# Query normalisation moved to ScalarE and into the softmax scale, with a new placing of the late modulation pieces in a hybrid decoder layer on one core

### What does this kernel compute?

```python
mod = jax.nn.silu(c) @ w_ada + b_ada              # (1, 6 * 2048): shift1, scale1, gate1, shift2, scale2, gate2
h = _modulate(_rms_norm(x, norm1_g), shift1, scale1)
proj = h @ w_in
rq, rk, rv, rg, dq, dk, dv, iq, ik, iw = split(proj)
...
dq = _rms_norm(dq, q_norm_g) * (HEAD_DIM ** -0.5)     # per head of 128
dk = _rms_norm(dk, k_norm_g)
y_dsa = _dsa_attention(dq, dk, dv, iq, ik, iw) * dsa_beta   # top-k mask, softmax(q k^T), times v
y_ret = jax.nn.silu(rg) * (ro * ret_beta)
x = x + gate1 * (jnp.concatenate([y_ret, y_dsa], axis=-1) @ w_out)
h = _modulate(_rms_norm(x, norm2_g), shift2, scale2)
return x + gate2 * (jnp.square(jax.nn.relu(h @ w_mlp1)) @ w_mlp2)
```

### What does the change do?

- ScalarE squares the queries and sums them (16 activations in each group, at r = 7 to 10), and GpSimd takes the root at r = 13 where it was 8. The queries are transposed without their norm. ScalarE, not VectorE, takes the transposed queries out of PSUM, times the gain. The norm's factor enters as the scale of the softmax's exponential and in the factor of the negated maximum.
- The modulation pieces start at chunk 16 where they started at 20, leave 12 slots free (six of them among the top-k slots), and end at chunk 89 where they ended at 106. In a slot they come after the rest of VectorE's work, not ahead of it. They add into two accumulators in turn. All odd pieces use a second row buffer.
- The attention result is split into `h[:, 0:8]` from chunk 105 on, where it was `h[:, 8:16]` after chunk 107. The retention result takes `h[:, 8:16]`.
- The last retention head is transposed inside the first chunk of the second half of the output projection (after its sixth product), where it stood ahead of that chunk.
- The value tile of a group is no longer copied, and the first projection's modulation rows (`first_rows`) are taken one chunk later in each round.

```diff
-Q_ADA = 20
-ADA_FREE = [q for q in range(Q_ADA, Q_WO) if q < Q_LOOP or (q - Q_LOOP) % PER_GQ not in (23, 24, 31, 32)]
+Q_ADA = 16
 ADA_SUMS = 16
-ADA_SLOTS = [ADA_FREE[5 * n:5 * n + 5] for n in range(ADA_SUMS)]
 ADA_PIECES = 4 * ADA_SUMS
-ADA_AT = [q for slots in ADA_SLOTS for q in slots[:4]]
-ADA_EARLY, ADA_LATE = range(1, 14, 2), range(15, 54, 2)
+ADA_REST = (32, 35, 38, 41, 44, 47, 51, 52, 59, 60, 91, 92)
+ADA_AT = [q for q in range(Q_ADA, Q_WO) if q not in ADA_REST][:ADA_PIECES]
+ADA_SUM_AT = [next(q for q in range(ADA_AT[4 * n + 3] + 2, Q_WO) if (q - Q_LOOP) % PER_GQ not in (11, 24, 28, 31, 36))
+              for n in range(ADA_SUMS)]
+ADA_EARLY = [n for n in range(ADA_PIECES) if n % 2 and ADA_AT[n] < Q_LOOP + Q_TURN_AT - 1]
+ADA_LATE = [n for n in range(ADA_PIECES) if n % 2 and Q_LOOP + Q_TURN_AT - 1 <= ADA_AT[n] < Q_LOOP + PER_GQ + 23]
...
+    ada_acc = [part_rows, at("ada_acc1", RC + 2048, [P, L])]
...
                 act.activation(prob[:, at_:at_ + span(i)], prob[:, at_:at_ + span(i)], ACT.Exp,
-                                   bias=mx[:, 4 + i:5 + i], accum_out=sums[:, i:i + 1]).then_inc(exp_done, 1)
+                                   scale=q_rstd(hd % PER_KV)[:, i:i + 1], bias=mx[:, 4 + i:5 + i],
+                                   accum_out=sums[:, i:i + 1]).then_inc(exp_done, 1)
...
+            def square_q(g, tb):
+
+                if tb == 0 and g > 0:
+                    act.wait_ge(logits_ready, PER_KV * g)
+                act.wait_ge(proj_free, 8 + 16 * g + tb + 1)
+                need(act, q_squared, 16 * g + 4 * tb)
+                for j in range(PER_KV):
+                    act.activation(junk[:, P * j:P * j + P], nat[:, tb, P * j:P * j + P], ACT.Square,
+                                   accum_out=ms[:, 4 * tb + j:4 * tb + j + 1]).then_inc(q_squared, 1)
+
+            def take_qT(g):
+
+                if g == 0:
+                    act.wait_ge(ada_added, ADA_EARLY[-1] + 1)
+                for j in range(PER_KV):
+                    act.wait_ge(q_turned, 4 * g + j + 1)
+                    act.activation(qT[:, j, :], pa[:, j, :], ACT.Copy, scale=q_gain[:, 0:1]).then_inc(qT_ready, 1)
...
-                if q == Q_WO - 1:
-                    act.wait_ge(chunk_used, Q_WO)
+                if q == Q_WO - 3:
+                    act.wait_ge(chunk_used, Q_WO - 4)
                     act.wait_ge(y_ready, HEADS)
                     for t in range(HEADS):
-                        act.activation(h[:, 8 + t, HI, :], y_raw[:, t, :], ACT.Copy).then_inc(yd_hi, 1)
+                        act.activation(h[:, t, HI, :], y_raw[:, t, :], ACT.Copy).then_inc(yd_hi, 1)
...
-            def square_q(g):
-
-                dve.wait_ge(proj_free, 8 + 16 * g + 4)
-                mean_square(lambda i: nat[:, i // 4, P * (i % 4):P * (i % 4) + P], 16, P)
-
-            def scale_q(g, blocks):
-                dve.wait_ge(rstd_ready, 4 + g)
-                for tb in blocks:
-                    n3 = nat[:, tb, :].rearrange("p (h d) -> p h d", h=4)
-                    dve.tensor_tensor(n3, n3, ms[:, 4 * tb:4 * tb + 4].unsqueeze(2).to_broadcast([P, 4, P]),
-                                      ALU.mult).then_inc(q_ready, 1)
...
+            def mean_q(g):
+
+                dve.wait_ge(q_squared, 16 * g + 16)
+                dve.tensor_scalar(ms[:], ms[:], 1.0 / P, EPS, ALU.mult, ALU.add).then_inc(ms_ready, 1)
...
+                acc = ada_acc[n // 4 % 2]
                 if n % 4 == 0:
-                    dve.wait_ge(mod_summed, 4 + n // 4)
+                    dve.wait_ge(mod_summed, max(4, 3 + n // 4))
...
+                    if last_head is not None and kk == 5:
+                        ret_back(last_head)
...
-                        for t in ((0, 1, 2, 3), (4, 5), (6, 7), ())[s]:
+                        for t in ((), (0, 1, 2, 3), (4, 5), (6, 7))[s]:
                             first_rows(cc, t)
...
             def q_transposes(g):
-                pe.wait_ge(q_ready, 4 * g + 4)
+                pe.wait_ge(proj_free, 8 + 16 * g + 4)
```

More of the change, by code:

```diff
@@ L162, in build @@
     w_idx = small("w_idx", NB, IDX_HEADS)
+    q_gain = small("q_gain", 8)
     RC = RB + 4352 + 2048
     part_rows = at("part_rows", RC, [P, L])
+    ada_acc = [part_rows, at("ada_acc1", RC + 2048, [P, L])]
     ada_rows = [at("ada_rows0", RC + 4096, [P, 4, 512]), at("ada_rows1", XR + 24576, [P, 4, 512]),
@@ L176, in build @@
     ikT = at("ikT", RC + 30720, [P, L])
-    v_cur = at("v_cur", RC + 32768, [P, NB, P])
     rstd1 = at("rstd1", RC + 32768, [P, L])
@@ L243, in build @@
     idx_added = sem("idx_added")
-    q_ready, q_turned, qT_ready = sem("q_ready"), sem("q_turned"), sem("qT_ready")
+    q_squared, q_turned, qT_ready = sem("q_squared"), sem("q_turned"), sem("qT_ready")
     rg_exp, stage_ready = sem("rg_exp"), sem("stage_ready")
@@ L325, in items_at, with q_rstd @@
         return range(sum(INDEX_ITEMS[:m]), sum(INDEX_ITEMS[:m + 1])) if 0 <= m < len(INDEX_ITEMS) else ()
+    def q_rstd(j):
+        return ms[:].rearrange("p (b h) -> p h b", b=NB)[:, j, :]
     def ada_pieces_at(q):
@@ L331, in ada_sum_at @@
     def ada_sum_at(q):
-        return [n for n, slots in enumerate(ADA_SLOTS) if q == slots[4]]
+        return [n for n, at_ in enumerate(ADA_SUM_AT) if at_ == q]
     def ada_buffer(n):
@@ L362, in ada_piece @@
                     sp.wait_ge(xT_stored, 16)
+                    sp.wait_ge(t_ready, KT)
                 if n == ADA_LATE[0]:
@@ L459, in _ @@
             sp.dma_start(xT_dram, resid[:]).then_inc(xT_stored, 16)
+            ada_piece(1)
             for u in range(U_IQ, U_MLP):
                 load_unit(u)
-                if u == U_IQ:
-                    ada_piece(1)
                 for q in range(4 * (u - 2), 4 * (u - 1)):
@@ L573, in slot @@
                     g, r = divmod(q - Q_LOOP, PER_GQ)
+                    if r in (7, 8, 9, 10):
+                        square_q(g, r - 7)
+                    if r == Q_TURN_AT:
+                        take_qT(g)
                     if r in LOGITS_AT:
@@ L577, in slot @@
                         take_pT(4 * g + TURNS_AT.index(r))
-                if q == Q_WO - 1:
-                    act.wait_ge(chunk_used, Q_WO)
+                if q == Q_WO - 3:
+                    act.wait_ge(chunk_used, Q_WO - 4)
                     act.wait_ge(y_ready, HEADS)
                     for t in range(HEADS):
-                        act.activation(h[:, 8 + t, HI, :], y_raw[:, t, :], ACT.Copy).then_inc(yd_hi, 1)
+                        act.activation(h[:, t, HI, :], y_raw[:, t, :], ACT.Copy).then_inc(yd_hi, 1)
+                if q == Q_WO - 1:
                     gate_exp(0)
@@ L596, in retention_hi @@
                 act.wait_ge(z_turned, k + 1)
-                act.activation(h[:, k, HI, :], pa[:, 0, :], ACT.Copy,
+                act.activation(h[:, 8 + k, HI, :], pa[:, 0, :], ACT.Copy,
                                scale=vec[:, V_RB + k:V_RB + k + 1]).then_inc(yr_hi, 1)
@@ L707, in slot @@
                     root(ms[:, 0:NB], ms[:, 0:NB], NB)
-                if Q_LOOP <= q < Q_WO and (q - Q_LOOP) % PER_GQ == 8:
+                if Q_LOOP <= q < Q_WO and (q - Q_LOOP) % PER_GQ == 13:
                     root(ms[:], ms[:], 16)
@@ L741, in _ @@
             dve.tensor_copy(vec[:, 0:V_ROWS], pa[:, 1, 0:V_ROWS]).then_inc(rows_taken, 1)
+            dve.wait_ge(rows_taken, 2)
+            own.step(dve.tensor_scalar(q_gain[:, 0:1], vec[:, V_QG:V_QG + 1], float(P) ** -0.5, None, ALU.mult))
             dve.wait_ge(silu_exp, 1)
@@ L947, in masked_logits @@
                 own.wait()
-                dve.tensor_scalar(mx[:, 4:8], mx[:, 0:4], -1.0, None, ALU.mult).then_inc(logits_ready, 1)
+                g, j = divmod(hd, PER_KV)
+                dve.wait_ge(rstd_ready, 4 + g)
+                dve.scalar_tensor_tensor(mx[:, 4:8], mx[:, 0:4], -1.0, q_rstd(j), ALU.mult,
+                                         ALU.mult).then_inc(logits_ready, 1)
             def normalise(hd):
@@ L971, in ada_add @@
                     if n % 4 == 0 and i == 0:
-                        last = dve.tensor_scalar(part_rows[:], ada_rows[b][:, i, :], c_col, None, ALU.mult)
+                        last = dve.tensor_scalar(acc[:], ada_rows[b][:, i, :], c_col, None, ALU.mult)
                     else:
-                        last = dve.scalar_tensor_tensor(part_rows[:], ada_rows[b][:, i, :], c_col, part_rows[:],
-                                                        ALU.mult, ALU.add)
+                        last = dve.scalar_tensor_tensor(acc[:], ada_rows[b][:, i, :], c_col, acc[:], ALU.mult, ALU.add)
                     if i < 3:
@@ L983, in _ @@
                     take_mod(n)
-                for n in ada_pieces_at(q):
-                    ada_add(n)
                 if q == Q_SMALL - 1:
@@ L1001, in _ @@
                     g, r = divmod(q - Q_LOOP, PER_GQ)
[L1002 to L1007, removed]
+                    if r == 12:
+                        mean_q(g)
```

(30 more changed lines are left out.)

### What does the profiler show before the change?

How to read it: one execution, slowest core, us unless ns; L and a number is a source line. 1 busy time by engine, 2 the same in 40 slices (tenths; PEclk the granted TensorE clock), 3 DMA queues, 4 the chain that set the end, 5 groups by cost and what they waited for, 6 DMA issues and landing times.

```text
span 2488.5 us, 26878 instructions
## 1 busy us (share of the span) xinstructions
PE 2395.3 (96%) x10926; PEld 1939.8 (78%) x10926; DVE 1007.3 (40%) x1430; ACT 624.2 (25%) x822; POOL 974.6 (39%) x414
## 2 busy tenths in 40 slices
PE   6999978999999899989999999999999999999999
PEld 3687667788877787878888888888888888888887
DVE  2226899767766576752122112122031131221121
ACT  4222311222222222232122122122231221221231
POOL 1333233334433233434444444444444444444442
PEclk8989989999999899989999999999999999999999
DMA  9954444557655642322332232332223322223331
GB/s 379 350 203 152 169 154 163 208 186 253 241 179 174 213 136 73 102 68 102 102 102 85 86 99 101 101 101 85 90 95 101 101 101 94 87 89 101 102 119 51
DMA packets 183650, 342.16 MB, mean 137 GB/s; under 512 B 4337, under 2 KB 31124, under 8 KB 182804
## 3 DMA queue, kind: packets, MB, share of 16 engines
q1 hardware_dynamic: 174944, 336.77, 39.6%
q10 hardware_dynamic: 8628, 4.28, 0.6%
HBM read 324.26 MB, written 16.78 MB: 137 GB/s over the span
## 4 chain that ended last, share of the span: by engine, by line
PE 83%; DVE 10%; DMA 4%; issue 1%; ACT 1%; SPq 0%; POOL 0%; ACTq 0%; DVEq 0%
PE pj L1160 48%; PE pa L1160 30%; DVE part_rows L974 4%; DMA ada_first<-w_ada_in 2%; DMA ada_rows<-w_ada_in 1%; DVE score L890 1%; DVE m L889 1%; PE pa L1230 1%; PE pa L1164 1%; DVE sq L1136 1%; DMA resid<-xT_dram 1%; PE pa L1349 1%; PE pa L1383 1%; PE pa L1224 0%; DVE junk L820 0%
## 5 line engine op out<-in xcount | busy, mean ns | idle before, releaser
L692 POOL TENSOR_TENSOR w_lo<-raw,w_hi 128x1024 fp32r<-128x1024 f32 (+1 forms) x396 | 955.6, 2414 | 1448.5 <-ACT w_hi L486 1448.4
L486 ACT ACTIVATE w_hi<-raw 128x1024 fp32r<-128x1024 f32 (+1 forms) x396 | 417.2, 1054 | 1626.7 <-PE pj L1160 1053.1
L1160 PE MATMUL pj<-h,w_hi 128*128 128x512 f32 x1664 | 523.0, 396 | 4.2 <-DVE h L785 2.5
L1160 PE MATMUL pj<-w_hi,h 128*128 128x512 f32 (+1 forms) x1536 | 484.6, 392 | 10.4 <-DVE rot L930 10.4
L1160 PEld LDWEIGHTS pj<-h,w_hi 128*128 128x128 f32 x1664 | 314.3, 191 | 75.5 <-issue 10.6
L1136 DVE TENSOR_TENSOR sq<-relu 128x512 f32<-128x512 f32 x64 | 160.5, 2508 | 516.6 <-ACT relu L648 516.6
L1160 PE MATMUL pa<-h,w_hi 128*128 128x512 f32 x1152 | 358.6, 393 | 0.0
L1160 PEld LDWEIGHTS pj<-w_hi,h 128*128 128x128 f32 x1536 | 290.2, 192 | 85.8 <-DVE rot L930 14.0
L1160 PE MATMUL pj<-h,w_lo 128*128 128x512 f32 x832 | 327.1, 393 | 0.0
L1160 PE MATMUL pj<-mid,w_hi 128*128 128x512 f32 x1024 | 317.8, 391 | 5.6 <-DVE mid L1140 5.6
L1160 PE MATMUL pa<-mid,w_hi 128*128 128x512 f32 x1024 | 316.2, 390 | 0.0
(11 more groups left out here) (160 smaller groups left out, 1504.6 us busy)
## 6 DMA issues: line engine op xcount, KB each, us to landing
raw<-w_mlp_in SPq DMA_DIRECT2D x64, 2048.0 KB, 8.5
ada_rows<-w_ada_in SPq DMA_DIRECT2D x64, 1024.0 KB, 5.1
raw<-w_in_in SPq DMA_DIRECT2D x22, 2048.0 KB, 8.3
ada_first<-w_ada_in SPq DMA_DIRECT2D x32, 1024.0 KB, 11.7
raw<-w_out_in SPq DMA_DIRECT2D x8, 2048.0 KB, 8.0
ret<-ret_dram SPq DMA_DIRECT2D x32, 256.0 KB, 4.0
raw<-w_in_in SPq DMA_DIRECT2D x4, 1792.0 KB, 14.4
x_nat<-x_in SPq DMA_DIRECT2D x4, 1024.0 KB, 11.0
```

The source lines that it names most:

```text
L486: act.activation(split_chunk(w_hi, u, j), raw_chunk(u, j), ACT.Copy).then_inc(hi_done, 1)
L692: pool.tensor_tensor(split_chunk(w_lo, u, j), raw_chunk(u, j), split_chunk(w_hi, u, j).bitcast(F32), ALU.subtract).then_inc(lo_done, 1)
L1160: last = pe.matmul(dst, lhs[a], rhs[b], start=start and n == 0, stop=stop and n == 2)
```

### What were the times without the change?

| | before |
|---|---|
| median of 3 runs, us | 2488.87 (2484.51 to 2489.16) |
| profiled execution: its own time / its span, us | 2490.25 / 2488.5 |
| TensorE matmuls busy | 2395.3 us, 96% |
| VectorE busy | 1007.3 us, 40% |
| ScalarE busy | 624.2 us, 25% |
| GpSimd busy | 974.6 us, 39% |
| mean granted TensorE clock | 0.977 of full speed |

### What was expected?

The prediction took TensorE to bound the kernel and summed 10 us (first softmax group), 20 us (late stops) and 3 us (last head) to 33 us less, so 2456 us, with a range of 2436 to 2477 us.

### What happened to the run time?

New time over old: 0.9876, so faster.

The changed kernel takes 2454.57 us (median of 4 runs, 2449.99 to 2461.25) against 2487.05 us for the kernel before on the same chip (median of 4): a ratio of 0.9876, 95% interval 0.9862 to 0.9891, or 32.5 us less. The profiled execution has a span of 2452.4 us and a mean granted clock of 0.986 (0.977 before).

A forecast was written before the change was run, and what follows sets the result against it.

The forecast's parts named there:

- 10 us in the first softmax group: First group: TensorE's 15.7 us wait for VectorE's scaled queries goes, longer waits at the softmax follow, about 10 us kept.
- 20 us for the late stops: 300 to 870 us: 12.8 us of accumulator waits, plus much of the idle and clock loss at 800 to 860 us.
- 3 us for the last head: End of output projection: transposing the last retention head inside the chunk saves about 3 of 4.8 us.
- the stop at the transposes: First group: TensorE's longest single stop, 15.7 us, for VectorE's scaled queries; removed outright, while VectorE stays behind.
- a comeback at the softmax: First softmax: TensorE arrives sooner and waits longer there, so about 10 us of the 15.7 remain.
- 15 us for the norm: First group: VectorE loses 16 squares, four scalings and some 4 us of small work, about 15 us in all.
- three more pieces ahead of the first logits: First group: the earlier start puts about 12 us of modulation pieces on VectorE there, partly in its free time.
- a way to be slower, with 10 us: Start of the kernel: the later first rows add 10 us, as part of the 2500 us case.
- The strongest way to be slower: Softmax and rotations: ScalarE's late splits and VectorE's backlog stop TensorE some 20 us more; start adds 10 us; 2500 us.

### Why the time was right and two of its terms were not

The forecast was 2456 us against a measured 2454.57 us. Its sum, 33 us less, was made of three terms: 10 us in the first softmax group, 20 us for the late stops, 3 us for the last head. Two of them missed by much, in opposite directions, and a fourth was missing. The stages gave 25.2 + 10.0 + 4.4 us, less 3.2 us at the start (36.1 us between the profiled executions, 32.5 us between the medians). That the total came within 2 us of the forecast is luck: 15 us too little in one term met 10 us too much in another and 3 us left out.

**The main cause of the gain.** VectorE set the pace from the last indexer product to the first softmax, and it got through that stretch 26.8 us sooner: its last top-k mask came 93.4 us after the last indexer product instead of 120.2. Of that, 14.6 us are the query norm's work and 8.8 us fewer multiply-adds of the modulation pieces; the rest is in small groups. TensorE's second head's logits followed the last mask by 34 to 38 us in every kernel that was traced, so they came 25.2 us sooner. When the old squares and scalings were put back on VectorE in the changed kernel, with nobody waiting for them, the kernel took 2472.1 us, 17.5 more, and the mask was 15.3 us later. When only TensorE's wait was put back, without the work, it took 2453.0 us, the changed kernel's time within the scatter. With the query norm's move alone, the kernel before took 2470.4 us, 16.7 less; with the new placing of the pieces alone it took 2481.9 us, 5.2 less. The two help each other: 25.2 us in the first group together against 15.0 and 5.4 apart, a difference that no run takes apart further, and the new placing alone makes a stop in the second group that the query norm's move removes.

**"About 10 us of the 15.7 in the first group": the term was too small, 25.2 us.** The prediction saw rightly that the stop at the transposes was a sign of VectorE's backlog. It went wrong in the step after that: it took the stop as the most that could be won and subtracted a comeback at the softmax. But a backlog costs at each place where TensorE meets VectorE. Before, between the last indexer product and the second head's logits, TensorE was idle for 26.8 us, not 15.7, and its matmuls took 8.1 us longer than now, as the granted clock was 0.87 instead of 0.96; after, 9.7 us of idle time are left. The comeback was there, but smaller than the 5.7 us subtracted: the waits for the rotations rose from 3.2 to 7.5 us. The right measure was the work removed from VectorE up to its last mask, and the prediction had that too: 15 us for the norm, where the trace shows 14.6 (its four scalings, put at 3.8 us, took 2.6), and the kernel with that move alone gained 15.0. Against it, it set 12 us for "three more pieces ahead of the first logits". That was the wrong sign. The extra pieces ran ahead of the last indexer product, where VectorE had room: that point was reached in 308.8 us with the pieces moved alone against 308.1, within the start's scatter. Between there and the last mask stood 9 pieces instead of 11 (34 multiply-adds instead of 41, 8.8 us less): one went to the rests in the top-k slots, and one comes behind the last mask because the pieces are now last in their slot.

**"20 us from the late stops": the term was too large.** It took all 12.8 us of waits for the sums of the modulation accumulator as late, where only 5.4 us lay behind 760 us; 6.4 us lay ahead of the second head's logits, in the stretch of the first term, and 1.0 between; and it took most of the 10 us idle and the clock loss between 800 and 860 us on top. Measured: 6.1 us from the fifth to the eighth head's logits, 6.5 us from there to the first retention state, and 2.6 given back among the retention heads, 10.0 in all. The idle time between 800 and 860 us is 8.9 us where it was 10.4, at a clock of 0.91 instead of 0.89. What stood behind the removed waits took their place: TensorE now waits 4.4 us for the retention heads' transfer, and 4.5 us instead of 3.7 for `innerT`, in a stretch in which VectorE waits 13.4 us for the residual's transfer. With the attention result split after the loop again, as before, there was a wait of 4.7 us for `h` in place of the 4.4, and the stretch was 1.1 us longer.

**"About 3 us of 4.8 at the last head": 4.4, somewhat more.** With the last retention head inside the chunk, the wait for it fell to 0.7 us, and the wait for the head's split that was expected in exchange is 0.9 us.

**No term for the start.** The first projection's modulation rows, taken one chunk later, were only named as a way to be slower, with 10 us. They cost TensorE a wait of 6.4 us for `h` and 2.2 us more for ScalarE, and save 2.8 us of the waits for transfers. With the old order put back the kernel took 2448.22 us, 6.4 less, where single runs scatter by several us; the traces' waits differ by 5.8 us.

**The strongest way to be slower didn't come.** It was 2500 us, with ScalarE in order behind VectorE's pieces, its splits late, and TensorE stopped for 20 us more. ScalarE did come to stand behind VectorE's pieces in one run: with VectorE's work put back, TensorE waited 6.7 us for ScalarE's transposed queries. In the changed kernel it doesn't wait there. ScalarE's own added work had room. The squares and their sums take 0.48 us each, 32 of them. The exponentials of 128x512 rose from 708 to 804 ns, those of 128x128 from 404 to 494 ns. The Trainium skill ("ScalarE: Activation LUTs", What ACT_TABLE_LOAD costs) says that each pointer operand of 128x1 adds about 93 ns to an activation; the trace agrees, with 90 to 96 ns for the scale that became one.

### What carries over to other kernels?

- When an engine in program order is behind, one long stop of another engine at it isn't the size of the prize: take the idle time of the whole stretch up to the point where the two meet last, and count the late engine's work up to that point. Work taken off it there counted nearly in full here (about 15 us of it put back made the last mask 15.3 us later), and work moved ahead to where it had room cost nothing that stands out of the scatter.
- Put a term to the stage that it lies in before adding it: half of a total of waits over the span (6.4 of 12.8 us here) can lie in a stretch that another term already covers. And behind a removed wait look for the transfer that lands next, since it can become the new one.
- Two changes to the same backlog shouldn't be priced apart: one of them can make a new stop that only the other removes.

### What did the runs show of the hardware?

VectorE's multiply-adds of the pieces have a median of 752 ns and a mean of 1044 ns in the kernel before, 2.9 us at most. All 39 of the 240 that took over 1 us overlap one of GpSimd's weight splits, and each ends 546 to 554 ns after the split's end; the 167 that overlap no split took 754 ns at most. An example, three multiply-adds (the changed kernel's timeline, 343 to 348 us: start, us, engine) and the split beside them:

```profile
342.48 4.35 DVE L999 SCALAR_TENSOR_TENSOR part_rows<-ada_rows,csilu,part_rows 128x512 f32<-128x512 f32 x3
```

```profile
343.37 2.91 POOL L724 TENSOR_TENSOR w_lo<-raw,w_hi 128x1024 fp32r<-128x1024 f32 x1 [3.04 <-ACT w_hi L494]
```

Three take 4.35 us instead of 2.26, and the last of them ends 0.55 us after the split. The Trainium skill ("SBUF — State Buffer", Who interferes with whom) says that a VectorE instruction with two SBUF inputs contends with a GpSimd instruction that reads SBUF, and that the one that comes second blocks until the first has ended; the trace agrees in these rows. MAX8, with one input, shows no such spread: 415 to 697 ns over its three widths in the kernel before. One input isn't enough to be clear of it, though: the query norm's small operation of 128x16 (`ms<-ms`) took 2.3 us beside a split in both groups of the kernel before, where the same form takes 0.17 us in the changed kernel with none beside it. So 34 multiply-adds took 34.4 us and 41 took 43.2, not 25.6 and 30.8. The squares on ScalarE cost 295 ns and 187 ns for reading the sum, where VectorE's took 424 ns and 80.
